# The first product of each small inversion level from 16 full 128x128 stationary tiles instead of 64 blocks of 32x32

## The diff under test

The copy of each group of diagonal blocks goes into the diagonal of `inv_u` as well, by VectorE, in four copies of 32 partitions after the transpose of each of the three `pack` steps (256, 128 and 128 elements per partition). The products Z of levels 1 to 4 take a whole 128x128 tile of `inv_u` as the stationary matrix and all 128 partitions of `upk` as the moving one: 16 matmuls of 32 columns instead of 64. The semaphore `packed` is renamed `spread` and counts the last copy.

```diff
                         for m in ... range(NT * DH):
                             if l < MASKED:
-                                for d in diagonal:
-                                    ins = nc.tensor.matmul(dst[d, m * B32:(m + 1) * B32], a_all[d, m, d], upk[d, m, :],
-                                                           start=True, stop=True)
+                                ins = nc.tensor.matmul(dst[:, m * B32:(m + 1) * B32], inv_u[:, m, :], upk[:, m, :],
+                                                       start=True, stop=True)
...
                     nc.vector.transpose(upk[:, m, :].rearrange("p m n -> p (m n)"),
-                                        tpk[:, m, :].rearrange("p m n -> p (m n)")).then_inc(packed, 1)
+                                        tpk[:, m, :].rearrange("p m n -> p (m n)"))
+
+                    dve.wait_ge(units_ready, 6)
+                    for d in diagonal:
+                        ins = nc.vector.tensor_copy(inv_u[d, m, d], corner[d, m, :])
+                    ins.then_inc(spread, 1)
```

More of the change, by code:

```diff
@@ L483, in build @@
         gated, dz_scaled = sem("gated"), sem("dz_scaled")
-        t_ready, packed, cornered = sem("t_ready"), sem("packed"), sem("cornered")
+        t_ready, spread, cornered = sem("t_ready"), sem("spread"), sem("cornered")
         units_ready, inv_set, t64_set = sem("units_ready"), sem("inv_set"), sem("t64_set")
@@ L814, in _ @@
                     if l == 1:
-                        pe.wait_ge(packed, 3)
+                        pe.wait_ge(spread, 3)
                     elif l < LEVELS - 1:
```

## The program it belongs to

```python
a_strict = jnp.where(strict, jnp.einsum("bhncd,bhnsd->bhncs", k_beta, kc) * decay, 0.0)
m = a_strict + jnp.eye(CHUNK, dtype=a_strict.dtype)
rhs = jnp.concatenate([v_beta, k_beta * jnp.exp(g_cum)[..., None]], axis=-1)
sol = lax.linalg.triangular_solve(m, rhs, left_side=True, lower=True, unit_diagonal=True)
```

## The kernel as it stood

| | |
|---|---|
| time, median of 3 runs | 391.31 us (388.79 to 392.37) |
| the profiled execution: time, span | 391.15 us, 389.4 us |
| mean granted TensorE clock | 0.99 |
| busy: TensorE / VectorE / ScalarE / GpSimd | 372.1 / 246.0 / 188.2 / 203.6 us |
| share of the chain that ended last, TensorE / VectorE / "issue" | 62% / 14% / 11% |
| the first products (line 827) begin in the span at | 290.6, 299.1, 310.9, 318.7 us |
| the first product of level 5 (line 831) begins at | 325.9 us |
| TensorE idle ahead of line 827, put down to "issue" | 3.9 us in 3 places, the longest 3.1 us |
| TensorE idle ahead of line 862, put down to "issue" | 1.7 us in 2 places, the longest 1.3 us |
| GpSimd zeroes `inv_u` (line 1531) | 261.8 us, 1.8 us long |

### Profiler output for the unedited kernel

How to read it: one execution, slowest core, us unless ns; L and a number is a source line. 1 busy time by engine, 2 the same in 40 slices (tenths; PEclk the granted TensorE clock), 3 DMA queues, 4 the chain that set the end, 5 groups by cost and what they waited for, 6 DMA issues and landing times.

```text
span 389.4 us, 8012 instructions
## 1 busy us (share of the span) xinstructions
PE 372.1 (96%) x3082; PEld 297.7 (76%) x3082; DVE 246.0 (63%) x542; ACT 188.2 (48%) x370; POOL 203.6 (52%) x177
## 2 busy tenths in 40 slices
PE   8899999999999999999899999999997878999996
PEld 7589776688877777777577777888785666899875
DVE  1824344899997887999997658787862144145432
ACT  5844444744446236235834694396575123434410
POOL 2558333279098535665656676776679422202510
PEclk9999999999999999999989999999999899999999
DMA  8562411113113321121321211131125410000022
GB/s 262 193 206 68 149 56 56 54 54 108 56 55 109 87 76 56 54 57 53 100 64 55 57 54 56 54 109 55 54 56 194 138 58 3 2 2 2 27 82 108
DMA packets 17205, 30.53 MB, mean 78 GB/s; under 512 B 3416, under 2 KB 3856, under 8 KB 17168
## 3 DMA queue, kind: packets, MB, share of 16 engines
q1 hardware_dynamic: 17168, 30.02, 24.9%
HBM read 27.92 MB, written 2.10 MB: 77 GB/s over the span
## 4 chain that ended last, share of the span: by engine, by line
PE 62%; DVE 14%; issue 11%; POOL 5%; ACT 4%; DMA 2%; SPq 1%; DVEq 0%; ACTq 0%; POOLq 0%
PE bank L656 37%; PE bank L675 6%; POOL w_lo L1488 4%; DVE arena L1343 3%; PE bank L619 3%; PE bank L765 3%; PE bank L746 2%; PE bank L782 2%; DMA arena<-in_x 2%; PE bank L882 2%; PE bank L862 1%; DVE arena L1341 1%; ACT arena L945 1%; DVE arena L1250 1%; PE bank L827 1%
## 5 line engine op out<-in xcount | busy, mean ns | idle before, releaser
L1488 POOL TENSOR_TENSOR w_lo<-w_raw,w_hi 128x512 fp32r<-128x512 f32 (+1 forms) x89 | 120.8, 1378 | 72.7 <-ACT w_hi L940 72.5
L945 ACT ACTIVATE arena<-bank 128x512 f32<-128x512 f32 (+4 forms) x91 | 45.5, 538 | 82.4 <-PE bank L619 35.6
L656 PE MATMUL bank<-in_hi,w_hi 128*128 128x512 f32 (+2 forms) x168 | 66.3, 395 | 0.9 <-ACT arena L945 0.6
L656 PE MATMUL bank<-w_hi,in_hi 128*128 128x512 f32 x160 | 66.1, 413 | 1.0 <-ACT gate L945 0.4
L656 PE MATMUL bank<-in_hi,w_lo 128*128 128x512 f32 (+2 forms) x168 | 64.1, 382 | 0.0
L656 PE MATMUL bank<-in_lo,w_hi 128*128 128x512 f32 (+2 forms) x168 | 64.0, 381 | 0.1
L656 PE MATMUL bank<-w_hi,in_lo 128*128 128x512 f32 x160 | 63.0, 394 | 0.0
L656 PE MATMUL bank<-w_lo,in_hi 128*128 128x512 f32 x160 | 62.9, 393 | 0.0
L1576 POOL TENSOR_SCALAR arena<-arena,small 128x128 f32<-128x128 f32 (+3 forms) x32 | 35.1, 1109 | 48.8 <-DVE small L1326 48.8
L940 ACT ACTIVATE w_hi<-w_raw 128x1024 fp32r<-128x1024 f32 (+1 forms) x45 | 47.0, 1049 | 24.8 <-PE bank L656 20.7
L1343 DVE SCALAR_TENSOR_TENSOR arena<-arena,cols 128x512 f32<-128x512 f32 x36 | 41.9, 1164 | 1.3
(11 more groups left out here) (180 smaller groups left out, 561.4 us busy)
## 6 DMA issues: line engine op xcount, KB each, us to landing
w_raw<-in_w_in SPq DMA_DIRECT2D x36, 512.0 KB, 3.6
arena<-in_x SPq DMA_DIRECT2D x8, 512.0 KB, 5.1
w_raw<-in_w_out SPq DMA_DIRECT2D x8, 512.0 KB, 3.7
out<-arena SPq DMA_DIRECT2D x8, 256.0 KB, 2.0
w_raw<-in_w_in SPq DMA_DIRECT2D x1, 288.0 KB, 6.7
consts<-constants SPq DMA_DIRECT2D x1, 144.0 KB, 4.5
gate<-constants SPq DMA_DIRECT2D x1, 80.0 KB, 5.9
dnw<-in_dn_norm_w SPq DMA_DIRECT2D x1, 64.0 KB, 5.4
```

The lines of the kernel that those rows point to most:

```text
L656: ins = nc.tensor.matmul(dst, a, b, start=(k == k_tiles(name)[0] and m == 0), stop=(k == k_tiles(name)[-1] and m == 2))
L945: nc.scalar.activation(dst, at_bank(key)[:, :] if src is None else src, func, **kw).then_inc(free(key), 1)
L1488: nc.gpsimd.tensor_tensor(w_lo[:, u % SPLIT_RING, c], w_raw[:, u % RAW_RING, c], w_hi[:, u % SPLIT_RING, c].bitcast(F32), ALU.subtract).th ...
```

## A guess before measuring

From 290 us TensorE was taken to bound the kernel: products +3.6, stalls and slow clock -5.4, copies +1.5, about -0.3 us; with stalls in U and level 5's stretch about -1, so 390.2 us, range 387.0 to 394.5.

## On the chip

The kernel now needs 3.1% more time.

| | before | changed |
|---|---|---|
| time, median | 389.75 us (6 runs: 388.79 to 392.37) | 405.02 us (6 runs: 400.10 to 408.22) |
| ratio, 95% interval | | 1.0306 [1.0263, 1.0349] |
| profiled execution: time, span | 391.15, 389.4 us | 400.10, 398.4 us |
| mean granted TensorE clock, profiled execution | 0.99 | 0.982 |
| TensorE records of matmuls | 3082 | 2698 |

The change is slower by 3.1%. The ratio leaves out two of the six executions (407.49 and 408.22 us, more than 1.5% above the quickest); the medians of the table don't. The profiled execution is the quickest of the six, so its trace shows less than the whole loss.

A forecast was written before the change was run, and what follows sets the result against it.

The forecast's parts named there:

- The copies: Twelve VectorE copies in the pack steps: about 2 us in all, delaying the first Z by about 1.5 us.
- The products: Products Z, levels 1 to 4: 32 records in 2.0 to 2.2 us against 1.2 us, 0.9 us longer per level.
- The "issue" waits: TensorE stalls in products Z and U: about 4 of 5.6 us go with 96 fewer records per level.
- The clock: Slow stretch behind the longest stall: 12 projection matmuls, 4.36 us against 3.00 us at full clock, 1.4 us to go.
- The strongest way to the other side: The long stall only moves to another product, caused by loading x: 3 to 4 us of gain fail, 394.5 us.

## Looking back

### Why the prediction was wrong

The prediction said 390.2 us (387.0 to 394.5), no change; the measured median is 405.02 us, ratio 1.0306 [1.0263, 1.0349], some 12 us. The main cause is in two parts. VectorE's twelve new copies wait for GpSimd's instructions and delay the first product by 7.1 us, and the full-tile products take 3.49 us each where the blocks took 1.22 us. With either of them alone, and more with both, TensorE's mean clock is lower (0.983 with the copies alone, 0.983 with the full tiles alone, 0.974 with both, 0.990 before).

**The copies (said: about 2 us, of which 1.5 us reach the first product).** This step failed by 5.6 us: it had no term for waiting on GpSimd. An uninterrupted copy does take 0.17 us for 128 elements, near the 0.15 us estimated. But the twelve together were busy for 8.98 us, because six of them took 1.2 to 1.3 us each, about the length of one GpSimd instruction running at that moment (1.25 us); the other six took 0.17 to 0.28 us. Counted from the same earlier TensorE step (`dec`), the first product began 28.9 us later in the changed kernel and 21.8 us later in the kernel before: 7.1 us of delay. With transposes in place of the copies, on the same tiles and at the same places beside GpSimd, the twelve took 4.16 us and the delay was 3.7 us. The page "SBUF — State Buffer" of the Trainium skill, section "Who interferes with whom", says that a VectorE copy in a two-port mode and a GpSimd instruction exclude each other for a whole instruction, and that whichever issues first holds the ports. By that rule the traces agree, with 0.17 us for a copy ahead of GpSimd's start and 1.28, 1.22 and 1.23 us for the next three. With the copies alone, and the old products, the kernel took 396.42 us against 391.71 us. The trace before held a warning: one and the same small VectorE operation took 0.16 us at 276.04 us, and 1.00 us at 284.32 us, where it ended together with GpSimd's instruction. That this is the same kind of wait is not shown.

```profile
276.04 0.16 DVE L1368 TENSOR_TENSOR small<-small 128x4 f32<-128x4 f32 x1
...
282.21 3.09 POOL L1488 TENSOR_TENSOR w_lo<-w_raw,w_hi 128x512 fp32r<-128x512 f32 x2 [3.25 <-ACT w_hi L940]
...
284.32 1.00 DVE L1368 TENSOR_TENSOR small<-small 128x4 f32<-128x4 f32 x1
```

**The products (said: 0.9 us more per level).** The mechanism, that the loading of full weights sets the pace, was right; the size missed by 5.5 us in four levels. It was taken from one pair of products of 16 columns that start 0.14 us apart, 70 ns a record, too short a series to show the pace. A series of 32 runs at 109 ns a record: 3.49 us a product at full clock against 1.22 us, so 2.3 us more per level. The row that would have said so was there: four matmuls of 128 moving columns on full float32 tiles, 101 ns a record. With no copies and 64 instead of 128 stationary columns the pace was 62 ns and the product 1.98 us. "TensorE: Matmul & The Clock Gate" in the Trainium skill, section "LDWEIGHTS (loading the stationary operand)", gives a load of P columns as about P / 1.2 ns; an estimate by it is 107 ns for 128 and 53 ns for 64. This case's 109 ns agrees, and its 62 ns is 9 ns above.

**The "issue" waits (said: 4 of 5.6 us go, and 1.4 us of slow clock with the longest).** The forecast of the waits held and was even too careful: all 5.6 us went, and the 0.9 us at level 5 too. That is most of why full tiles alone, with 9 us more of product time, cost only 2.8 us by the medians (394.49 against 391.71 us). The slow clock behind the longest went from its place, but more came elsewhere. The cause given for the waits, that fetching instructions does not keep up with very short ones, was not tested by itself. What speaks for it: they go when a product has a quarter of the records in three times the time; they shrink to 3.8 us when the whole stage starts later; and two of them, 0.7 and 2.0 us, are back when the products have the few records but run faster (64 stationary columns). Between these two lie 127 records, as between those of the kernel before from 311 us on.

**The clock (not in the sum as a loss).** The prediction counted the clock only as a gain. Mean granted clock fell from 0.990 to 0.974; worked out as span x (1 - clock), that is 3.9 us lost before and 10.7 us after, 6.8 us more. By the trace, 1.8 us of that lies behind a wait of 2.5 us at 276 us, ahead of the first product, where VectorE set the time; so some 5 of the 12 us are an estimate of what the clock cost. Part of it follows idle time: TensorE waited 3.62 us for the copies, and the product behind it ran at the lower level, 7.04 us instead of 3.49. The 64 blocks behind the same wait took 1.81 us instead of 1.22; the full tiles have more to lose at half clock. But when that wait was filled with extra matmuls, the product took 3.76 us and the kernel 402.4 us, ratio 1.0309: nothing was won that shows against the noise, and in its trace the clock fell later. With full tiles it falls without any idle time as well: with them alone, TensorE was busy from 290 to 330 us, and 12 projection matmuls behind a product still took 5.28 us instead of 3.00 us. The products of that run were of zeros; with true numbers and the wait filled, a matmul right behind a later product took 0.63 us instead of 0.39 us, with no gap before it either. With 64 instead of 128 stationary columns and no copies the mean clock was 0.995. It doesn't fall each time: in the changed kernel's trace it is full from 310 us on, through the last three products. What decides it is not shown.

**Why the whole is more than its parts.** Copies alone cost 1.1%, full tiles alone 0.6%, both 3.1%. Part of this can be worked out: each change alone is partly paid back by "issue" waits that shrink or vanish, about 2.7 us of them with the copies alone and 6.5 us with the full tiles alone. Only 6.5 us were there, so together they can't pay twice. In span x clock the parts add 1.8 and 0.2 us, the whole 5.1 us; the waits paid twice make up 2.7 of the 3.1 us between them. The rest of the difference lies in the clock (2.8 us each alone, 6.8 us together, so 1.2 us more than the sum) and is not followed further. The 1.8 us off the path stand both in the copies alone and in the whole, so they don't change this comparison.

**The strongest way to the other side (said: the long "issue" wait only moves, 394.5 us).** It didn't happen in the changed kernel. With 64 stationary columns, where TensorE ran faster, a wait of 2.0 us did appear in the second product U, so such a wait can move. The kernel was slower for reasons that the prediction had as small terms of its sum.

What stays open is why some executions of the changed kernel lose 7 us to the clock and others 12 us; traces exist of one execution each. A variant that gives the copies to ScalarE was not tried.

### What to carry to other kernels

Before merging small products into full tiles, take the pace of a full stationary tile from a long series in the same data type with few moving columns, and multiply by the number of records: here 109 ns a record for 128 stationary columns, two records a tile, made 16 full tiles (3.49 us) slower than 64 blocks (1.22 us). Before adding a plain float32 copy to VectorE on the path, look at what GpSimd runs at that moment, and count up to one GpSimd instruction for each copy; several small instructions in a row can wait several times. When two changes each remove the same wait, their prices alone don't add up.

### What the runs showed of the hardware that was not expected

- A float32 copy of 32x128 on VectorE took 0.17 us alone and 1.22 to 1.28 us beside GpSimd instructions of 1.25 us. A transpose of the same size took about 0.3 us beside the same instructions.
- TensorE's clock fell to its lower level (12 projection matmuls in 5.28 instead of 3.00 us) behind a product of full float32 tiles with 32 moving columns, with TensorE busy without a gap from 290 us to the fall, between 302 and 303 us. In other executions such products left the clock full.
- Filling an idle stretch of 3.6 us with matmuls kept the clock full for the next product (3.76 instead of 7.04 us) and did not show in the kernel's time (ratio 1.0309 with it, 1.0306 without).
